# An attention stage reordered: query rotation and three weight splits moved to GpSimd, logits behind the searches, product with V by four heads

**Trace summary.** The page is one execution under the profiler, slowest core; times in us unless marked ns, Lnnn a source line. Parts: engine busy times, 40 slices in busy tenths (PEclk is TensorE's granted clock), DMA queues, the critical chain, the costliest instruction groups (busy, mean ns, idle before and its releaser), DMA issues. The chain is left out here.

```text
span 1978.9 us, 17751 instructions
## 1 busy us (share of the span) xinstructions
PE 1555.8 (79%) x6307; PEld 1020.7 (52%) x6307; DVE 1167.0 (59%) x2088; ACT 617.1 (31%) x959; POOL 560.6 (28%) x559
## 2 busy tenths in 40 slices
PE   6899989965958667777567739577699967669997
PEld 1445466643833223333223314455599856659985
DVE  2433237644636777677777576496576447746743
ACT  2588252210122122221224231101344334434432
POOL 0100000000447777777777776000000004000000
PEclk9799998766979878888878879889799979679999
DMA  9022234402589999999999998300555533124551
GB/s 346 6 80 85 100 114 140 158 24 85 194 292 354 401 410 408 403 409 407 365 388 408 384 361 331 128 0 24 188 181 183 175 128 130 43 85 148 182 194 52
DMA packets 156000, 420.21 MB, mean 212 GB/s; under 512 B 19100, under 2 KB 19964, under 8 KB 155912
## 3 DMA queue, kind: packets, MB, share of 16 engines
q0 software_dynamic: 73728, 268.47, 35.0%
q1 hardware_dynamic: 71576, 140.84, 21.1%
q10 hardware_dynamic: 10608, 9.77, 1.5%
HBM read 417.98 MB, written 1.05 MB: 212 GB/s over the span
## 5 line engine op out<-in xcount | busy, mean ns | idle before, releaser
L665 PE MATMUL bank<-arena 128*128 128x512 f32 (+7 forms) x1768 | 479.6, 447 | 147.1 <-ACT arena L1409 96.3
L665 PEld LDWEIGHTS bank<-arena 128*128 128x128 f32 (+2 forms) x1768 | 296.0, 222 | 334.3 <-issue 202.2
L665 PE MATMUL bank<-ring,arena 128*128 128x512 f32 x736 | 341.9, 625 | 113.2 <-ACT arena L1409 76.4
L665 PEld LDWEIGHTS bank<-ring,arena 128*128 128x128 f32 x736 | 147.2, 202 | 304.1 <-issue 242.4
L625 POOL DMA_INDIRECT arena<-in_peer_u,arena x144 | 159.2, 1106 | 493.4 <-DVE arena L2130 447.8
L1721 DVE TENSOR_TENSOR w_split<-ring,w_split 128x2048 fp32r<-128x2048 f32 (+1 forms) x78 | 175.7, 2253 | 186.9 <-ACT w_split L1566 186.2
L1721 DVE TENSOR_TENSOR arena<-arena 128x512 f32<-128x512 f32 (+7 forms) x281 | 211.2, 765 | 85.9 <-ACT arena L1291 43.1
L2140 DVE SCALAR_TENSOR_TENSOR arena<-arena 128x1024 f32<-128x1024 f32 x144 | 175.0, 1226 | 81.8 <-DMA arena<-in_peer_u,arena 78.2
L1566 ACT ACTIVATE w_split<-ring 128x2048 fp32r<-128x2048 f32 (+1 forms) x78 | 146.5, 1878 | 194.0 <-PE bank L665 188.1
L665 PE MATMUL bank<-x_high,w_split 128*128 128x256 f32 x1024 | 188.7, 287 | 4.0 <-DVE x_low L1721 4.0
L665 PE MATMUL bank<-arena,ring 128*128 128x256 f32 (+1 forms) x608 | 173.2, 447 | 6.7 <-ACT arena L1245 2.1
(11 more groups left out here) (243 smaller groups left out, 1394.3 us busy)
## 6 DMA issues: line engine op xcount, KB each, us to landing
ring<-in_mlp_w SPq DMA_DIRECT2D x64, 1024.0 KB, 5.5
ring<-in_w_ada SPq DMA_DIRECT2D x24, 1024.0 KB, 7.5
ring<-in_w_in SPq DMA_DIRECT2D x16, 1024.0 KB, 7.6
ring<-in_peer_w_query SPq DMA_DIRECT2D x8, 1024.0 KB, 6.3
ring<-in_att_w_in SPq DMA_DIRECT2D x8, 1024.0 KB, 5.1
ring<-in_w_out SPq DMA_DIRECT2D x4, 1024.0 KB, 6.3
arena<-in_norm_g ACTq DMA_DIRECT2D x8, 512.0 KB, 4.6
ring<-in_att_w_out SPq DMA_DIRECT2D x4, 1024.0 KB, 5.0
```

Source lines behind the costliest of these rows:

```text
L665: return nc.tensor.matmul(o, lhsT, rhs, start=first, stop=last)
```

**Old kernel.**

| | us |
|---|---|
| median of 3 runs (1974.9, 1976.2, 1989.1) | 1976.2 |
| the profiled execution | 1980.74 |
| its span in the profile | 1978.9 |
| busy: PE, DVE, ACT, Pool | 1555.8, 1167.0, 617.1, 560.6 |

**Computes.**

```
proj = h @ w_in                                  # q 1024 | k 256 | v 256 | qi 512 | ki 64 | wi 8 columns
q, k, qi, ki = rope(q), rope(k), rope(qi), rope(ki)
score = sum_h relu(qi_h @ ki.T) * wi_h           # the index: 8 heads of 64
score = where(causal, score, -inf)
idx = top_k(score, 64)                           # 64 keys per query
att = where(valid, q @ k[idx].T * 64 ** -0.5, -inf)   # 16 heads, 4 of them share a key head
out = softmax(att) @ v[idx] @ w_out
```

**Modification.**

- PE: the index products come behind `columns(0, 0)`, and `columns(2, 1)` ahead of the turns of qi. ACT's read-outs are in the matching order.
- DVE: the low part of the last query tile comes after the scores of both token tiles; no low part and no rotation is left between the searches and the logits, which follow at once.
- Pool: rotates q heads 8 to 15 too (two more tiles), and after the key masks makes the low parts of the first three output tiles, counted by a semaphore of their own (`pool_low`). PE and SP wait for it through `wait_low`.
- PE turns four heads ahead and multiplies four heads with V as soon as their turned banks are out; `pT1` and `pv1` are cut into two jobs each. The turned probabilities of the first token tile are copied out by ACT, between its exponentials of the second; before, DVE did it between its logits.

```diff
@@ -370,11 +381,12 @@
                 alloc(f"y{j // 4}", 1)
             alloc(f"bu{j}", 1)
         for name, n in [("glu", 2), ("ssm_out", 4), ("T_mlp0", 4), ("mlp0a", 32), ("mlp0b", 4), ("T_att", 4),
-                        ("att3", 2), ("att4", 2), ("att2", 2), ("rTi", 4), ("idx", 8), ("att0", 2), ("att1", 2),
-                        ("rTk", 2), ("rTq0", 2), ("rTq1", 2), ("att_s0", 8), ("att_s1", 8), ("pT0", 4), ("pv0", 2),
-                        ("pT1", 8), ("pv1", 2), ("T_atto", 4), ("att_out", 4), ("T_mlp1", 4), ("mlp1a", 32),
+                        ("att3", 2), ("att4", 2), ("att2", 2), ("rTi", 4), ("att0", 2), ("idx", 8), ("att1", 2),
+                        ("rTk", 2), ("rTq", 4), ("att_s0", 8), ("att_s1", 8), ("pT0", 4), ("pv0", 2),
+                        ("pT1a", 4), ("pv1a", 1), ("pT1b", 4), ("pv1b", 1), ("T_atto", 4), ("att_out", 4), ("T_mlp1", 4), ("mlp1a", 32),
                         ("mlp1b", 4)]:
-            alloc(name, n)
+            held = bank_of[-2:] if name == "idx" else []
+            alloc(name, n, [b for b in range(BANKS) if b not in held])
 
 
...
@@ -549,6 +561,16 @@
         def by_rows(ap):
             return ap.rearrange("p (r w) -> p r w", r=ROWS)
 
+        tile_of_split = {q: n for n, q in split_no.items()}
+        pool_split0 = split_no[tile_no["att_out0"]]
+
+        def wait_low(eng, q):
+
+            if pool_split0 <= q < pool_split0 + 3:
+                eng.wait_ge(pool_low, q - pool_split0 + 1)
+            else:
+                eng.wait_ge(w_low, q + 1 - (3 if q >= pool_split0 else 0))
+
...
@@ -650,13 +672,19 @@
                 pool.wait_ge(rel_used, 4 * t + 4)
                 pool.affine_select(out=idx_s[:, t, seen(t)], in_=idx_s[:, t, seen(t)], compare_op=ALU.is_ge, fill=-1.0e38,
                                    base=t * P, pattern=[[-1, P * (t + 1)]], channel_multiplier=1).then_inc(idx_causal, 1)
-            for t in range(TT):
-                wait_read_out(pool, jobs["att0"] + t)
-                pool_rope(t, 0, 8, [roped[:, t, 0:8, :]])
+            for n in range(2):
+                for t in range(TT):
+                    wait_read_out(pool, jobs[f"att{n}"] + t)
+                    pool_rope(t, 512 * n, 8, [roped[:, t, 8 * n:8 * n + 8, :]])
             for t in range(TT):
                 pool.wait_ge(keep_ready, t + 1)
                 pool.affine_select(out=keep[:, t, seen(t)], in_=keep[:, t, seen(t)], compare_op=ALU.is_ge, fill=NEG,
                                    base=t * P, pattern=[[-1, P * (t + 1)]], channel_multiplier=1).then_inc(keep_causal, 1)
+            q1 = split_no[tile_no["att_out0"]]
+            for q in range(q1, q1 + 3):
+                pool.wait_ge(w_high, q + 1)
+                w = w_split[q % SPLIT_SLOTS]
+                mark(pool, pool.tensor_tensor(w[:, 1], wtile(tile_of_split[q]), w[:, 0].bitcast(F32), ALU.subtract), pool_low)
 
...
@@ -1076,11 +1104,12 @@
                 columns(n, 0)
                 columns(n, 1)
             columns(2, 0)
+            columns(2, 1)
             pe.wait_ge(roped_ready, 1)
             for t in range(TT):
                 turn(jobs["rTi"] + 2 * t, [roped[:, t, 16 + 2 * i:18 + 2 * i, :] for i in range(4)])
                 turn(jobs["rTi"] + 2 * t + 1, [krope[:, t, 4, :]])
-            columns(2, 1)
+            columns(0, 0)
             for j in range(4):
                 wait_read_out(pe, jobs["rTi"] + j)
             for t in range(TT):
@@ -1092,7 +1121,6 @@
                         last = mm(ps(job)[:, b * L:b * L + P * (t + 1)], qiT[rows, 2 * (g // 2) + b, t * P:(t + 1) * P],
                                   kTa[rows, 4, seen(t)], True, True)
                     last.then_inc(full(job), 1)
-            columns(0, 0)
             columns(0, 1)
             columns(1, 0)
...
@@ -1100,15 +1128,13 @@
                 pe.wait_ge(pool_roped, t + 1)
                 turn(jobs["rTk"] + t, [krope[:, t, i, :] for i in range(4)])
             for t in range(TT):
-                pe.wait_ge(pool_roped, TT + t + 1)
-                turn(jobs["rTq0"] + t, [roped[:, t, 2 * i:2 * i + 2, :] for i in range(4)])
-            pe.wait_ge(roped_ready, 2)
+                for n in range(2):
+                    pe.wait_ge(pool_roped, TT * (n + 1) + t + 1)
+                    turn(jobs["rTq"] + 2 * t + n, [roped[:, t, 8 * n + 2 * i:8 * n + 2 * i + 2, :] for i in range(4)])
             for t in range(TT):
-                turn(jobs["rTq1"] + t, [roped[:, t, 8 + 2 * i:10 + 2 * i, :] for i in range(4)])
-            for name in ("rTk", "rTq0", "rTq1"):
-                for t in range(TT):
...
@@ -1117,23 +1143,33 @@
                         last = mm(ps(job)[:, b * L:b * L + P * (t + 1)], qTa[rows, 2 * (g // 2) + b, t * P:(t + 1) * P],
                                   kTa[rows, g // 2, seen(t)], True, True)
                     last.then_inc(full(job), 1)
+
+            def turn_probs(t, g):
+
+                pe.wait_ge(prob_ready, 4 * t + g + 1)
+                for s in range(t + 1):
+                    turn(turned_job(t, g, s), [prob[t][:, 4 * g + b, s * P:(s + 1) * P] for b in range(4)])
+
+            def take_values(t, g):
+
+                for s in range(t + 1):
+                    wait_read_out(pe, turned_job(t, g, s))
+                job = value_job(t, g // 2)
+                if g % 2 == 0:
+                    wait_bank_free(pe, job)
+                for h in range(4 * g, 4 * g + 4):
+                    for s in range(t + 1):
+                        last = mm(ps(job)[:, (h % 8) * HD:(h % 8 + 1) * HD], pT[t][:, s, h, :],
+                                  v_tok[:, s, HD * (h // 4):HD * (h // 4) + HD], s == 0, s == t)
+                if g % 2 == 1:
+                    last.then_inc(full(job), 1)
+
             for t in range(TT):
+                turn_probs(t, 0)
                 for g in range(4):
-                    pe.wait_ge(prob_ready, 4 * t + g + 1)
-                    for s in range(t + 1):
-                        turn(jobs[f"pT{t}"] + (t + 1) * g + s,
-                             [prob[t][:, 4 * g + b, s * P:(s + 1) * P] for b in range(4)])
-                for j in range(4 * (t + 1)):
-                    wait_read_out(pe, jobs[f"pT{t}"] + j)
-                for g in range(2):
-                    job = jobs[f"pv{t}"] + g
-                    wait_bank_free(pe, job)
-                    for b in range(8):
-                        h = 8 * g + b
-                        for s in range(t + 1):
-                            last = mm(ps(job)[:, b * HD:(b + 1) * HD], pT[t][:, s, h, :],
-                                      v_tok[:, s, HD * (h // 4):HD * (h // 4) + HD], s == 0, s == t)
-                    last.then_inc(full(job), 1)
+                    if g < 3:
+                        turn_probs(t, g + 1)
+                    take_values(t, g)
             pe_transpose(pe, "atto", o_att, 2)
             wait_transposed(pe, "atto", 0, 2)
...
@@ -1655,21 +1691,38 @@
             store(0)
             act_split(act, q1)
             store(1)
-            for name, dst in (("rTk", kTa[:, 0:4]), ("rTq0", qTa[:, 0:4]), ("rTq1", qTa[:, 4:8])):
-                for t in range(TT):
-                    turned_out(jobs[name] + t, dst[:, :, t * P:(t + 1) * P])
-                if name == "rTq0":
+            for t in range(TT):
+                turned_out(jobs["rTk"] + t, kTa[:, 0:4, t * P:(t + 1) * P])
+            for t in range(TT):
+                for n in range(2):
+                    turned_out(jobs["rTq"] + 2 * t + n, qTa[:, 4 * n:4 * n + 4, t * P:(t + 1) * P])
+                if t == 0:
                     act_split(act, q1 + 1)
             act_split(act, q1 + 2)
...
+            def first_probs_out(g):
+                turned_out(turned_job(0, g, 0), pT[0][:, 0, 4 * g:4 * g + 4, :])
+
+            for g in range(4):
+                exponentials(0, g)
+            exponentials(1, 0)
+            first_probs_out(0)
+            first_probs_out(1)
+            exponentials(1, 1)
+            first_probs_out(2)
+            first_probs_out(3)
+            exponentials(1, 2)
+            exponentials(1, 3)
             act_split_tokens(act, "atto", split_no[tile_no["att_out0"]], 2, lambda n: act_tail_block(act, "att_out", n))
             act_rms(act, 5)
...
@@ -2397,26 +2450,20 @@
                         if b == 0:
                             do(ins)
                     mark(dve, ins, rel_used)
-                if t == 0:
-                    split_low(q0 + 9)
+            split_low(q0 + 9)
             kept_keys(0)
-            split_low(q1)
             kept_keys(1)
-            for t in range(TT):
-                wait_read_out(dve, jobs["att1"] + t)
-            rope_pairs(512, 8, [(roped[:, :, 8:16, :], 0, 8)])
-            split_low(q1 + 1)
-            split_low(q1 + 2)
-            for t in range(TT):
-                dve.wait_ge(keep_causal, t + 1)
-                for k in range(4):
-                    logits(t, k)
```

(58 more changed lines are left out.)

12 lines of the change are left out of this document (6 added, 6 removed).

**Predicted.** Attention was bound by DVE's order, then the softmax. V products at 1704.0 plus 28 gave 1732.0, the output product 1737.5, 4.9 us earlier: 1976.2 - 5 = 1971 us; range 1960 to 1981, forecast's own 1968 to 1974.

**Effect.** Run time went down by 0.7%.

The changed kernel takes 1968.99 us, the median of 12 runs (1962.83 to 1973.31); the kernel before, run beside it, 1983.41 (12 runs, 1974.9 to 1989.12). The ratio is 0.993, with a 95% interval of 0.9911 to 0.9949: a gain of 14 us (10 to 18), clear of no change, and within 1%. The forecast was a gain of 5 and 1971 us. That 1971 and 1969 lie so close is partly luck: the forecast was subtracted from a median of three runs, 1976.2, which became 1983.4 with twelve. The gain is what has to be explained, and it was almost three times the forecast.

What follows compares the result with a forecast made beforehand.

Steps and rivals of the forecast that it cites:

- Step 1: Index products behind a block of query columns: begin near 1650.1, second tile's scores end near 1660.3, PE loses nothing.
- Step 2: DVE's two searches without the low part between them (2.85 us): end at 1678.3, 2.4 us earlier.
- Step 3: Pool rotates all query heads in 17.6 us, ending at 1680.6, behind the searches; logits start at 1682.4, 9.3 us earlier.
- Step 4: Three low parts on Pool, 4.66 us each, hold DVE's negations; about 8 of the 9.3 us are given back.
- The holds: DVE's small negations in the logits wait until Pool's running subtraction ends; first three groups ready at 1686.2, 1691.1 and 1696.0.
- the negations pass: Rival: four-column negations are not held by Pool; V products start at 1697.3, 11.6 us gained, 1964.6 us; chance 0.2.
- Pool's low parts become the pace: Rival: Pool's fp32r low parts take longer than 4.66 us; slower from 6.3 us each, 1985 at 9.3; chance 0.1.
- the logit passes are held too: Rival: DVE's logit passes also wait for Pool; 3.7 us later than forecast, gain 1.2, 1975 us; chance 0.1.
- Step 5: ACT copies the first tile's turned probabilities behind the second tile's first exponentials; copy ends at 1704.0, when V products start.
- Step 6: PE's products with V by four heads run without gaps: 28 us, between 25.3 and 30.2 at the lower clock.
- the tail: Stretch from the end of the V products to the output product: 5.5 us, staying as before.

Runs made afterwards that it cites:

- j: The changed kernel executed once more, with no edit; 1970.82 us (1 run).
- f: Made from b: index products, reads of block 2 and 4 and last query tile's low part back where the kernel before had them; 1961.62 us, ratio 0.9878.
- e: Made from b: rotation of query heads 8 to 15 back on DVE, behind the second search; 1970.85 us, ratio 0.9916.
- a: Changed kernel with logits of opposite sign, a minimum for the maximum and exponential scale -1, so no negation on DVE; 1964.64 us, ratio 0.9894.
- b: Changed kernel with Pool's three low parts waiting until all eight groups of logits are ready; 1959.74 us, ratio 0.9899.
- h: a and b together, plus a dummy exponential ahead of the logits and ACT's first-tile copies one exponential group earlier; 1963.2 us, ratio 0.9885.
- c: Changed kernel with PE turning all heads of a token tile first, products still waiting by four heads; 1970.46 us, ratio 0.9942.
- g: Made from b: PE turns all heads of a token tile and waits for all turned banks before any V product; 1973.76 us, ratio 0.9936.
- k: b executed once more, with no edit; 1958.53 us (1 run).

**Why the prediction was right and wrong.**

In the frame of the execution after, each time of the prediction moves by 4.12.

- *Step 1.* Index products forecast at 1654.2, measured at 1652.59; causal fill held by the low part beside it, 2.44 us, as said. Without the low part such a fill took 0.40. The first miss is the clock of the projections: j is 1.4 us later. f adds that the step was worth nothing measurable.
- *Step 2.* The searches were forecast to end at 1682.4 and ended at 1682.07, though their last two TENSOR_SCALARs took 0.76 and 0.77 beside Pool's rotations, in place of 0.29.
- *Step 3.* Pool's rotations were forecast to end at 1684.7 and ended at 1683.26 (1681.99 + 1.27), and PE's last turns waited for Pool, not for the searches. Logits: 9.3 us earlier forecast, 10.1 measured in after and 8.8 in j. e shows that this part carries.
- *Step 4.* 4.66 us forecast for a low part on Pool, 4.58 measured; by the figure of the Trainium skill ("GPSIMD Engine Reference", section 3.1), 4497 ns, three end 0.2 us too early. The holds were forecast to the end of each Pool instruction and came so; groups ready at 1690.3, 1695.2 and 1700.1 forecast, at 1688.59, 1693.18 and 1697.78 measured. The rivals "the negations pass", "Pool's low parts become the pace" and "the logit passes are held too" fell by these rows. The price of the holds was put at 6.7 us at the first V product; from the index products a and b put it at 6.0 to 6.2 and at 5.7 to 5.8. The gain, 14 us, is one that the rival "the negations pass" would have given (9 to 14), so the time alone would have spoken for the wrong mechanism.
- *Step 5.* First V product forecast at 1708.1, measured at 1706.30, 1.8 earlier, of which 1.2 are the clock of the projections (j: 97.62). Its releaser was named wrongly: not ACT's copy but a logits pass of DVE on the same bank (idle 3.78, L2401). In after this costs 0.5 us, since ACT's two copies ran from 1705.15 for 1.23 and the first of them was over near 1705.8; in h it was the limit.
- *Step 6 is the step that failed, by size.* I priced the chain of V products at 28 us, between 25.3 (rates of before) and 30.2 (all at the lower clock). It took 21.09, below the lower end. The lower end held the second tile's 12.01 of the earlier trace rows as if this were what 64 such products cost; it was what they cost at a clock that had fallen: 0.50 from about 1727 on in before. After took 8.07 for them, c 7.26. I reasoned that short turns between products would keep the clock low; instead it rose between 1718 and 1720, behind sixteen turns in a row, and stayed up. This is 6.9 of the 9.6 us by which the output product came earlier than forecast (122.1 against 131.7 from the turn); 1.8 are step 5, 0.9 the tail, which I had left as it was and whose turns ran at the higher clock too. In j the chain is 6.8 of 8.2 us.
- *Missed altogether:* all behind the output product's start was to move with it. The clock fell in the output product's first microseconds, and 1.70 us were given back.

That the time lay in the range does not make step 6 right: the excess of 9.6 us is small beside a range of 21 us.

One reading stays an argument. In before and g, PE stands still for some 2.4 us ahead of the second tile's products, and these then run at 0.50 for most of their length. In after and c there is no pause and they run at 1.00, but for the first microsecond in after. Four traces agree, but a pause alone is not enough. The output product in b and in k, the same kernel, after the same pause:

```profile
1714.36 0.70 PE L694 MATMUL bank<-w_split,x_high 128*128 128x512 f32 x2 [2.51 <-DVE x_low L1775]
...
1718.57 1.19 PE L694 MATMUL bank<-w_split,x_high 128*128 128x512 f32 x2 [2.51 <-DVE x_low L1775]
```

In b no fall followed, in k the product began at the lower rate. No run put in a pause by itself, so what makes the clock fall is not shown, nor what makes it rise early or late in the chain.

**What to carry to other kernels.**

Work moved to Pool is not free while DVE is on the critical path: list DVE's instructions that stand beside it, down to the ones of 0.17 us, and either remove those that get held (a) or place Pool's work where DVE is off the path (b). Before pricing a run of small matmuls from a row of the trace, look up the clock of that row's stretch; where PE waited for all pieces ahead of them (before, g), the lower rate behind the pause cost more than the pause: in g 4.1 us against 2.4. That the pause brings the lower rate is not shown. Compare stages from a common first instruction, since two executions differed by 4 us ahead of anything that was changed, and best from the last one that stands at the same place in both: from the index products two executions of one kernel agreed within 0.15 us.

**What the runs showed of the hardware.**

A DVE TENSOR_SCALAR on 128x4 numbers, 0.17 us alone, took 2.92 us beside Pool's 4.58 us subtractions and ended with them each time; tensor_reduce and passes with one input from PSUM kept 0.69 and 0.88. DVE holds Pool as well: a causal fill of 128x256, 0.40 us alone, took 2.44 beside a low part on DVE. A row of 128x64 fp32 products kept PE busy without a gap at 0.50 for 7.06 us (before, c, g). In after PE worked without a gap from 1706.30 and the granted clock rose only near 1719, behind sixteen 128x128 turns in a row; in b it rose some 5 us after the first V product. In every trace of a changed kernel but b's the output product ran some 3 us near its beginning at the lower rate, 0.63 for a single 512-column product and 0.39 afterwards; in b it had 0.39 from the start.
